# The last megabytes of a gate weight: 1 MB in three loads behind the expert gathers, or 2 MB in five

## The diff under test

The stream carries three units (3 MB, 6 blocks) of the gate and not two (2 MB, 4 blocks). The tail is 2 blocks in one ring buffer and not 4 in two. It arrives in three loads: the front of block 6 (384 KB) behind gather 29 (counted from 0), the front of block 7 (384 KB) behind gather 30, both backs (256 KB) behind gather 31. Before there were five: the fronts of blocks 4 and 5 (768 KB) behind gather 28, that of block 6 behind 29, that of block 7 behind 30, and two loads of 256 KB with the backs behind 31. TensorE does no tail block ahead of the last gather's matmuls any more. The bytes in total are the same.

```diff
@@
-UNITS_OF = {"modT": 4, "in": 2, "out": 4, "pq": 4, "gate": 2}
+UNITS_OF = {"modT": 4, "in": 2, "out": 4, "pq": 4, "gate": 3}
@@
-TAIL_K = KC // 2
+TAIL_K = KC - 2
@@
             pool.wait_ge(*used(TAIL - RING))
-            gather_landed(pool, N_GATHERS - 4)
-            pool.dma_start(tail_front(4, 6), gate_tail[:, 0:2 * G * FRONT]).then_inc(front_loaded[4], 16)
-            pool.wait_ge(*used(TAIL + 1 - RING))
             gather_landed(pool, N_GATHERS - 3)
-            pool.dma_start(tail_front(6, 7), gate_tail[:, UNIT:UNIT + G * FRONT]).then_inc(front_loaded[6], 16)
+            pool.dma_start(tail_front(TAIL_K), gate_tail[:, 0:G * FRONT]).then_inc(front_loaded[TAIL_K], 16)
             gather_landed(pool, N_GATHERS - 2)
-            pool.dma_start(tail_front(7, 8), gate_tail[:, UNIT + G * FRONT:UNIT + 2 * G * FRONT]).then_inc(front_loaded[7], 16)
+            pool.dma_start(tail_front(KC - 1), gate_tail[:, G * FRONT:2 * G * FRONT]).then_inc(front_loaded[KC - 1], 16)
             gather_landed(pool, N_GATHERS - 1)
-            for pair in range(2):
-                pool.dma_start(tail_backs(pair), gate_tail[:, UNIT * pair + 2 * G * FRONT:UNIT * pair + UNIT]
-                               ).then_inc(back_loaded[pair], 16)
+            pool.dma_start(tail_backs(), gate_tail[:, 2 * G * FRONT:UNIT]).then_inc(backs_loaded, 16)
@@
-                if j == N_GATHERS - 1:
-                    gate_front_block(TAIL_K)
-                    gate_front_block(TAIL_K + 1)
                 gather_landed(e, j)
@@
             gate_front_block(KC - 2)
             gate_front_block(KC - 1).then_inc(gate_ready, 1)
-            gate_back_pair(0)
-            gate_back_pair(1).then_inc(gate_ready, 1)
+            gate_backs().then_inc(gate_ready, 1)
```

More of the change, by code:

```diff
@@ L214, in unit, with tail_front, tail_backs @@
             return ring[n % RING][:, 0:UNIT]
-        def tail_front(k0, k1):
-            at = (k0 - TAIL_K) % 2
-            return unit(TAIL + (k0 - TAIL_K) // 2)[:, G * FRONT * at:G * FRONT * (at + k1 - k0)]
+        def tail_front(k):
+            at = G * FRONT * (k - TAIL_K)
+            return unit(TAIL)[:, at:at + G * FRONT]
         def tail_back(k):
[L221 to L225, removed]
+            at = G * FRONT * 2 + G * BACK * (k - TAIL_K)
+            return unit(TAIL)[:, at:at + G * BACK]
+        def tail_backs():
+            return unit(TAIL)[:, G * FRONT * 2:UNIT]
         def made(part):
@@ L263, in build @@
         gathered = [sem(f"gathered{s}") for s in range(RING)]
-        front_loaded = {k: sem(f"front_loaded{k}") for k in (4, 6, 7)}
-        back_loaded = [sem(f"back_loaded{pair}") for pair in range(2)]
+        front_loaded = {k: sem(f"front_loaded{k}") for k in range(TAIL_K, KC)}
+        backs_loaded = sem("backs_loaded")
         units_used, mod_units_used = sem("units_used"), sem("mod_units_used")
@@ L841, in gate_front_block, with gate_backs @@
             def gate_front_block(k):
-                if k in front_loaded:
-                    e.wait_ge(front_loaded[k], 16)
+                e.wait_ge(front_loaded[k], 16)
                 for dq in range(G):
-                    last = gate_front(c_col[:, k:k + 1], dq, tail_front(k, k + 1)[:, FRONT * dq:FRONT * dq + FRONT],
+                    last = gate_front(c_col[:, k:k + 1], dq, tail_front(k)[:, FRONT * dq:FRONT * dq + FRONT],
                                       start=False, stop=(k == KC - 1))
                 return last
-            def gate_back_pair(pair):
-                e.wait_ge(back_loaded[pair], 16)
-                for k in range(TAIL_K + 2 * pair, TAIL_K + 2 * pair + 2):
+            def gate_backs():
+                e.wait_ge(backs_loaded, 16)
+                for k in range(TAIL_K, KC):
                     for dq in range(G):
@@ L1185 @@
     source["out", 0] = units(w_out[0], 2)
-    by_pair = w_gate[TAIL_K * P:].reshape(2, 2, P, G, DQ).transpose(0, 2, 1, 3, 4)
+    by_block = w_gate[TAIL_K * P:].reshape(KC - TAIL_K, P, G, DQ).transpose(1, 0, 2, 3)
     by_quad = w_pq[0].reshape(D, G, QUADS, 2 * P)
@@ L1207 @@
                          [(0, 0), (0, PITCH - UNIT + 16)]),
-        "gate_tail": np.concatenate([by_pair[..., 0:FRONT].reshape(2, P, -1), by_pair[..., FRONT:].reshape(2, P, -1)],
-                                    axis=2).transpose(1, 0, 2).reshape(P, 2 * UNIT),
+        "gate_tail": np.concatenate([by_block[..., 0:FRONT].reshape(P, -1), by_block[..., FRONT:].reshape(P, -1)], axis=1),
         "keys_in": sub_keys[0].reshape(2 * PEER_H, NKEYS, P).transpose(2, 0, 1),
```

## The program it belongs to

```python
mod = jax.nn.silu(c) @ w_ada[layer] + b_ada[layer]
sh_m, sc_m, gt_m, sh_f, sc_f, gt_f = jnp.split(mod[:, None, :], N_MOD, axis=-1)
...
mixed = jnp.concatenate([att, ret.astype(att.dtype)], axis=-1) @ w_out[layer]
x = x + gt_m * mixed
h = rmsnorm(x, norm_ffn_g[layer]) * (1 + sc_f) + sh_f
x = x + gt_f * peer_ffn(h, w_pq[layer], sub_keys[layer], u_emb[layer], v_emb[layer])
...
return rmsnorm(x, norm_final_g)
```

## Where the time went without the edit

| | |
|---|---|
| median of 3 runs | 282.16 us (281.23 to 282.4) |
| the profiled execution: its own time, its span on the slowest core | 281.68 us, 279.5 us |
| spans of the 8 cores | 276.8 to 279.5 us |
| busy share PE, PEld, DVE, ACT, POOL | 60%, 31%, 57%, 14%, 15% |
| moved by DMA on that core | 90.92 MB, mean 325 GB/s |
| chain that ended last: DMA, PE, DVE | 47%, 28%, 17% of the span |
| of it `ring<-experts`, `ring<-stream`, `ring<-gate_tail` | 26%, 13%, 2% |

### Profiler output for the unedited kernel

How to read it: one execution, slowest core, us unless ns; L and a number is a source line. 1 busy time by engine, 2 the same in 40 slices (tenths; PEclk the granted TensorE clock), 3 DMA queues, 4 the chain that set the end, 5 groups by cost and what they waited for, 6 DMA issues and landing times.

```text
span 279.5 us, 3461 instructions; the slowest of 8 cores (276.8 to 279.5 us)
## 1 busy us (share of the span) xinstructions
PE 167.5 (60%) x1350; PEld 85.3 (31%) x1350; DVE 160.2 (57%) x402; ACT 37.7 (14%) x93; POOL 41.9 (15%) x47
## 2 busy tenths in 40 slices
PE   1865008997499999996594554463433343334954
PEld 1753004544344446554262113210000000001632
DVE  6535995339992798925303926975445444544543
ACT  2313003000101301124021003210000000000020
POOL 3000000000000000000000574266243341000120
PEclk9988556999999999999768555555555555555795
DMA  6999999999999999999999999999999999999980
GB/s 148 309 343 352 340 352 342 339 344 341 341 341 324 315 348 338 348 340 341 332 348 348 346 339 336 307 327 341 344 347 340 329 354 347 341 341 341 330 302 23
DMA packets 13217, 90.92 MB, mean 325 GB/s; under 512 B 1629, under 2 KB 1937, under 8 KB 2577
## 3 DMA queue, kind: packets, MB, share of 16 engines
q1 hardware_dynamic: 7632, 53.88, 56.6%
q0 software_dynamic: 5216, 36.18, 38.2%
q10 hardware_dynamic: 353, 0.64, 1.0%
HBM read 90.56 MB, written 0.13 MB: 324 GB/s over the span
## 4 chain that ended last, share of the span: by engine, by line
DMA 47%; PE 28%; DVE 17%; issue 3%; ACT 2%; POOL 1%; SPq 1%; DVEq 0%; POOLq 0%; ACTq 0%
DMA ring<-experts,eid 26%; PE ps L884 18%; DMA ring<-stream 13%; DVE ring L537 8%; DMA h<-x_far,far_at 5%; DMA ring<-gate_tail 2%; PE ps L874 2%; PE ps L929 2%; PE ps L912 1%; PE ps L892 1%; POOL ring L364 1%; DMA own<-own_in 1%; DVE shared L781 1%; DVE h L547 1%; PE ps L1122 1%
## 5 line engine op out<-in xcount | busy, mean ns | idle before, releaser
L364 POOL DMA_INDIRECT ring<-experts,eid x32 | 36.7, 1147 | 189.4 <-DVE eid L733 149.6
L781 DVE CUSTOM_DVE_ANT_0 shared<-ring,shared 128x1024 f32<-128x1024 f32 x32 | 39.2, 1225 | 44.0 <-DMA ring<-experts,eid 43.9
L1122 PE MATMUL ps<-ring,lhs 128*32 128x256 f32 x256 | 32.7, 599 | 48.9 <-DVE lhs L772 48.9
L884 PE MATMUL ps<-ring,h 128*128 128x512 f32 x128 | 56.2, 595 | 0.0
L537 DVE CUSTOM_DVE_ANT_0 ring<-ring,c_row 128x1024 f32<-128x1024 f32 x40 | 46.4, 1219 | 4.1 <-ACT c_row L385 2.6
L884 PEld LDWEIGHTS ps<-ring,h 128*128 128x128 f32 x128 | 23.8, 190 | 28.2 <-issue 28.1
L1122 PEld LDWEIGHTS ps<-ring,lhs 128*32 128x32 f32 x256 | 7.2, 136 | 72.0 <-issue 71.2
L481 ACT ACTIVATE gelus<-dots 128x1 f32<-128x1 f32 x32 | 6.5, 203 | 85.6 <-DVE dots L781 85.6
L385 ACT ACTIVATE shared<-ps 128x512 f32<-128x512 f32 (+2 forms) x17 | 8.2, 505 | 66.9 <-PE ps L892 24.9
L1084 PE MATMUL ps<-ring,hfT 128*32 128x256 f32 x128 | 12.3, 532 | 7.8 <-DMA ring<-stream 7.7
L929 PE MATMUL ps<-h,ring 128*64 128x256 f32 x16 | 5.2, 498 | 18.5 <-ACT h L413 18.5
(11 more groups left out here) (224 smaller groups left out, 180.1 us busy)
## 6 DMA issues: line engine op xcount, KB each, us to landing
ring<-stream SPq DMA_DIRECT2D x49, 1024.0 KB, 31.1
ring<-ridden SPq DMA_DIRECT2D x1, 1336.0 KB, 17.2
h<-keys_in SPq DMA_DIRECT2D x1, 1024.0 KB, 24.2
ring<-gate_tail POOLq DMA_DIRECT2D x1, 768.0 KB, 11.0
ring<-gate_tail POOLq DMA_DIRECT2D x2, 384.0 KB, 8.1
h<-x_near ACTq DMA_DIRECT2D x1, 512.0 KB, 5.6
ring<-experts,eid POOLq DMA_INDIRECT x32, 36.4
ring<-gate_tail POOLq DMA_DIRECT2D x2, 256.0 KB, 4.3
```

The costliest lines, as they stand in the source:

```text
L364: pool.indirect_dma_start(out=unit(n), out_offset=None, in_=experts, in_offset=bass.IndirectOffsetOnAxis(ap=eid[:, j:j + 1], axis=0)).then ...
L781: e.tensor_tensor_reduce(u_prod, unit(n)[:, 0:D], h_spread, 1.0, 0.0, ALU.mult, ALU.add, dots[:, j:j + 1]).then_inc(dot_ready, 1)
L884: last = e.matmul(ps[:, banks[c], :], h[:, c, k, :], block_w, start=(k == 0), stop=(k == KC - 1))
L1122: last = e.matmul(ps[quarter(dq), EXPERTS, 0:DQ], lhs[j % LHS_RING][:], unit(n)[:, first:first + DQ], start=(j == 0), stop=(j == N_GATHERS ...
```

## Measured

Run time stayed within half a per cent, up by 0.46%.

| | before | after |
|---|---|---|
| median | 281.97 us (280.67 to 283.01, 21 runs) | 283.16 us (282.43 to 285.72, 21 runs) |
| ratio | 1 | 1.0046 (95% interval 1.0031 to 1.006) |
| span of the profiled execution, slowest core | 279.5 us | 281.9 us |

The change costs 1.2 to 1.3 us (0.0046 x 282). That is clear of the noise, though under half a per cent.

The account below looks back on a forecast made before the run. The prediction took DMA to bound the kernel where the change acts. It summed 282.2 us, plus 0.7 for the later front addition, less 0.4 for fewer, smaller loads, to about 282.5 us, 80% between 280.9 and 284.1 us.

Parts of the forecast that it names:

- DMA bounds the kernel there, and a unit ahead of the gathers moves them by up to 3.0 us: Gather stretch: DMA is full at 347 GB/s, so the 1.05 MB unit moved ahead delays all gathers up to 3.0 us.
- In the middle it costs nothing, though TensorE is held to about 184 us: Mid-kernel: a third gate unit may hold TensorE to about 184 us, but over ten queued gathers keep DMA from running dry.
- The last gather lands 2.4 us later, as some of the tail always moved beside the gathers: End: last gather lands at an estimated 270.9 us instead of about 268.5, 2.4 us later.
- The expert sum is out 0.5 us sooner behind its landing, as no front blocks stand ahead: After the last landing: expert sum takes 3.7 us less about 0.5 us, done at 274.0 us.
- The front addition begins when the expert sum is out, 0.7 us later than before: End, VectorE: expert sum is done at 274.0 us, 0.7 us later than the addition began before, at 273.31 us.
- The backs need 3.3 us and land 0.9 us later: Last tail load: issued at 271.2 us, 256 KB needing about 3.3 us against 4.9, landing about 274.5 us, some 0.9 later.
- Fewer, smaller loads win 0.4 us back: Last stretch: DMA's share of 0.81 leaves about 0.4 us to be won by fewer, smaller loads.
- The sum, 282.5 us: Whole kernel: 282.2 + 0.7 - 0.4, about 282.5 us; chance of within 0.5% was 0.54.
- the two shifts need not cancel: End: gathers landing up to 3.0 us later and a tail 3.0 us shorter need not balance.

## Afterwards

### Why the time went up, and where the prediction held

The main cause: the change takes a megabyte from where part of its transfer is hidden and puts it where none is. Measured as the mean of the 8 cores on one chip, the last expert gather landed 2.8 us later (270.43 against 267.62 us), and the work from that landing to the output's store took 1.8 us less (6.79 against 8.60 us). The store came 1.0 us later; the timed loss is 1.2 to 1.3 us. The transfer of the megabyte takes 3.06 us at 343 GB/s.

Each of the two halves was also measured alone, on that same chip. A spare megabyte loaded behind the gathers of the changed kernel moved the last gather's landing by only -0.2 us, made the work behind it 2.0 us longer, and cost 0.77% (2.2 us). The same kernel set beside the kernel before has the same bytes behind the gathers, a megabyte more ahead of them, and no TensorE block ahead of the last gather's matmuls: the last gather landed 2.6 us later, the work behind it took 0.2 us more, and the time was 2.9 us longer.

Behind the last gather's landing stands a series that no byte shortens: dot product, GELU, the small matrix, 8 matmuls, the copy out of PSUM, 3.1 to 3.2 us in all in the changed kernel, and then the additions and the norm. In the kernel before, the tail's second megabyte came in under that series. In the changed kernel too little was left to fill DMA there, and even just ahead of the landing. In the two microseconds ahead of it DMA moved 204 and 221 GB/s in the mean of the cores (two traces), where it had moved 327 and 323. In the two behind it DMA moved 182 and 169, where it had moved 293 and 251.

The steps of the prediction, one by one:

- *DMA bounds the kernel there, and a unit ahead of the gathers moves them by up to 3.0 us.* Right, though it was somewhat more: the last landing moved by 2.8 and 3.4 us in the mean of the cores, and the ninth gather's had already moved by 2.5 and 3.5 us.
- *In the middle it costs nothing, though TensorE is held to about 184 us.* Right: it was held to 181.88 us, DMA's share stayed at 0.98 or more, and from 170 to 200 us DMA moved 334 GB/s against 332 and 333 before. The Trainium skill, on the page DMA: Bandwidth & Descriptors, section Queues, rings and completion order, says that each DMA engine takes turns between the queue rows that have work. The trace agrees: beside the gathers the stream's units became ready 6.1 and 6.0 us apart (169.80, 175.88, 181.88 us), twice the 3.06 us of a unit alone.
- *The last gather lands 2.4 us later, as some of the tail always moved beside the gathers.* This step failed in its size. It landed 3.5 us later on the core from which the prediction worked, and 3.4 and 2.8 us later in the mean of the cores in two pairs of traces. What of the tail moves beside the gathers hardly delays them: from the start of the dot product on gather 28 (of 0 to 31) to the last landing it took 9.61 and 9.74 us with 2 MB in the tail, and 9.46 and 9.77 us with 1 MB.
- *The expert sum is out 0.5 us sooner behind its landing, as no front blocks stand ahead.* The cause was right. On the core from which the prediction worked it took 3.4 us in place of 3.7, on a clock of 0.5. In the mean of the cores the gain was larger than forecast: from 4.5 to 3.1 or 3.2 us. There TensorE had waited for the 768 KB load, with the fronts of blocks 4 and 5, before it took the last gather's matmuls; on one core this held them back by 2.1 us.
- *The front addition begins when the expert sum is out, 0.7 us later than before.* This step failed too. It left out TensorE's 16 front matmuls, which stand behind the last gather's: the addition came 0.3 us after the copy at full clock and 0.9 us where the clock was 0.5. It began 3.0 us later than before on the core from which the prediction worked, and 1.6 and 0.8 us later in the mean. With 8 of the matmuls moved ahead of the gather's matmuls the gap from copy to addition shrank to some 0.04 us on most cores, and the kernel took 1.0013 times the time before, against 1.0046.
- *The backs need 3.3 us and land 0.9 us later.* The load took 3.3 us. The back addition came 3.0 us later on that core, and 1.6 and 0.9 us later in the mean.
- *Fewer, smaller loads win 0.4 us back.* No run showed it. Releasing all three loads one gather earlier gave 1.0044 times the time before, no gain either.
- The sum, 282.5 us, was 0.7 us under the 283.16 us measured, inside the range of 280.9 to 284.1. That it came so near was in part luck. The landing, the front matmuls and the 0.4 us all pulled it down, while the time won before the expert sum was out, forecast at 0.5 us and 1.3 to 1.4 us in the mean, pulled it up. The idea that the two shifts need not cancel was right.

What stays open is, first, how much of a megabyte's transfer is hidden behind the last landing. On the chip of the spare megabyte it cost 2.1 to 2.2 us of its 3.06. On another chip the kernel before, set beside one that leaves out a megabyte of its tail, cost 3.1 us (2.1 to 4.0) more, so there it may be that nothing was hidden.

Open is, second, how much the lower granted clock at the end adds. With dummy matmuls kept up through the last gather the kernel took 1.0009 (0.9979 to 1.0039) times the time before. That could be most of the loss or little of it, while the trace shows the chain behind the landing only 0.2 to 0.3 us shorter.

### What to carry to other kernels

In a kernel that DMA bounds to its end, sort loads by what work is still to do once they have landed. Those with the longest work behind them go first, those with the shortest go last, and there should be enough of the latter to keep DMA at full rate through the serial work behind the former. To judge a move between the two places, read two numbers for each core: when the last long load lands, and how long the chain behind it is. The Trainium skill says on the page Perfetto Trace Analysis, section Optimization Strategy, that a kernel can have several regimes with different engines most contended, and that interleaving them may help. Here the kernel before interleaved DMA's last megabyte with the compute chain, and the change undid part of it.

### What the runs showed of the hardware

- A load issued behind gather 28 hardly delayed the three gathers still under way: 768 KB took 11.0 us from issue to landing in the kernel before, and with a spare megabyte issued there and behind the last gather, the last gather still landed no later (270.26 against 270.43 us). On the page of the kernel before, the loads of the tail are these (KB each, median us to landing); those of the changed kernel follow.

```profile
ring<-gate_tail POOLq DMA_DIRECT2D x1, 768.0 KB, 11.0
ring<-gate_tail POOLq DMA_DIRECT2D x2, 384.0 KB, 8.1
...
ring<-gate_tail POOLq DMA_DIRECT2D x2, 256.0 KB, 4.3
```

```profile
ring<-gate_tail POOLq DMA_DIRECT2D x2, 384.0 KB, 5.7
...
ring<-gate_tail POOLq DMA_DIRECT2D x1, 256.0 KB, 3.3
```

- With less queued beside them, the loads of 384 KB landed in 5.7 us in place of 8.1.
- DMA's share and its rate part at the end: from 270 to 272 us the share was 0.63 and the rate 103 GB/s, in the changed kernel, against a rate of 341 at 1.00 in the steady stretch. A share of the engines' time says little about bytes there.
- Two chips differed by 1.2% on the kernel before (285.89 and 282.48 us), over twice the effect under study. So times are compared on one chip, and across chips only as ratios to the kernel before.
